# Channel means of a LayerNorm from a tile sum made on GpSimd, and one weight split moved to GpSimd

**Trace summary.** How to read it: one execution, slowest core, us unless ns; L and a number is a source line. 1 busy time by engine, 2 the same in 40 slices (tenths; PEclk the granted TensorE clock), 3 DMA queues, 4 the chain that set the end, 5 groups by cost and what they waited for, 6 DMA issues and landing times.

```text
span 1241.0 us, 26310 instructions
## 1 busy us (share of the span) xinstructions
PE 1234.3 (99%) x9696; PEld 1181.4 (95%) x9696; DVE 851.0 (69%) x1619; ACT 458.1 (37%) x1042; POOL 509.0 (41%) x429
## 2 busy tenths in 40 slices
PE   9999999999999999999999999999999999999999
PEld 9999988888887899999999999999999999999998
DVE  7699898989987756997554646464655564555546
ACT  7212545545556263443232313141323232232320
POOL 0232532332323035235554646464546455545540
PEclk9999999999999999999999999999999999999999
DMA  7225053434437020015252332324251516120213
GB/s 249 80 56 166 27 182 124 147 99 130 149 115 288 21 67 18 1 35 171 69 169 68 129 104 90 117 77 160 60 176 42 194 34 203 34 68 34 68 43 144
DMA packets 60737, 130.47 MB, mean 105 GB/s; under 512 B 15600, under 2 KB 28400, under 8 KB 60144
## 3 DMA queue, kind: packets, MB, share of 16 engines
q1 hardware_dynamic: 55648, 128.90, 31.6%
q10 hardware_dynamic: 5024, 0.68, 0.3%
HBM read 120.09 MB, written 43.28 MB: 132 GB/s over the span
## 4 chain that ended last, share of the span: by engine, by line
PE 97%; DVE 1%; ACT 1%; DMA 0%; issue 0%; POOL 0%; ACTq 0%; DVEq 0%
PE ps L451 29%; PE ps L452 28%; PE ps L453 28%; PE ps L955 2%; PE ps L924 1%; PE ps L990 1%; PE ps L997 1%; PE ps L974 1%; PE ps L920 1%; PE ps L934 1%; PE ps L902 1%; DVE uc L1663 1%; PE ps L1038 1%; PE ps L946 0%; DMA raw<-in_w_stream 0%
## 5 line engine op out<-in xcount | busy, mean ns | idle before, releaser
L700 POOL TENSOR_TENSOR ring<-rawf,ring 128x512 fp32r<-128x512 f32 x184 | 244.2, 1345 | 254.1 <-ACT ring L1557 246.6
L2151 DVE TENSOR_TENSOR y<-ps,y 128x362 f32<-128x362 f32 (+1 forms) x264 | 141.1, 536 | 116.9 <-PE ps L453 116.9
L1557 ACT ACTIVATE ring<-rawf 128x512 fp32r<-128x512 f32 x180 | 106.5, 623 | 267.4 <-PE ps L453 174.7
L1663 DVE SCALAR_TENSOR_TENSOR uc<-uc,small 128x1024 f32<-128x1024 f32 x240 | 192.4, 863 | 0.3
L451 PE MATMUL ps<-ah,ring 128*128 128x364 f32 (+1 forms) x528 | 172.6, 327 | 0.0
L452 PE MATMUL ps<-al,ring 128*128 128x364 f32 (+1 forms) x528 | 172.4, 327 | 0.0
L453 PE MATMUL ps<-ah,ring 128*128 128x364 f32 (+1 forms) x528 | 172.1, 326 | 0.0
L452 PE MATMUL ps<-ml_a,ring 128*128 128x272 f32 x384 | 110.9, 289 | 0.0
L453 PE MATMUL ps<-mh_a,ring 128*128 128x272 f32 x384 | 110.7, 288 | 0.0
L452 PE MATMUL ps<-ml_c,ring 128*128 128x272 f32 x384 | 110.6, 288 | 0.0
L453 PE MATMUL ps<-mh_c,ring 128*128 128x272 f32 x384 | 110.6, 288 | 0.0
(11 more groups left out here) (230 smaller groups left out, 3258.1 us busy)
## 6 DMA issues: line engine op xcount, KB each, us to landing
rawf<-in_w_ffn SPq DMA_DIRECT2D x132, 256.0 KB, 2.8
raw<-in_w_stream SPq DMA_DIRECT2D x26, 512.0 KB, 4.7
skt<-in_kT_c SPq DMA_DIRECT2D x32, 384.0 KB, 5.2
sv<-in_v_c SPq DMA_DIRECT2D x32, 384.0 KB, 4.9
xr<-in_xT SPq DMA_DIRECT2D x8, 544.0 KB, 5.5
out_yT<-y SPq DMA_DIRECT2D x7, 544.0 KB, 2.7
y<-in_xT SPq DMA_DIRECT2D x1, 3264.0 KB, 15.7
out_nv_p<-vn SPq DMA_DIRECT2D x32, 64.0 KB, 1.7
```

The source lines that it names most:

```text
L700: pool.tensor_tensor(ring[:, slot, 1, :], src, ring[:, slot, 0, :].bitcast(F32), ALU.subtract).then_inc(fw_lo, 1)
L1557: act.activation(ring[:, slot_of(j), 0, :], rawf[:, r, :], ACT.Copy).then_inc(fw_hi, 1)
L1663: dve.scalar_tensor_tensor(out=dst, in0=src, scalar=w, in1=dst, op0=ALU.mult, op1=ALU.add).then_inc(s, 1)
L2151: dve.tensor_tensor(y[:, oc, b0:b0 + bn], bank(banks[m % len(banks)], bn), y[:, oc, b0:b0 + bn], ALU.add).then_inc(dn_y, 1)
```

**Timings so far.**

- time, median of 3: 1242.81 us (1242.74 to 1242.86)
- profiled execution: 1242.85 us, its span in the profile 1241.0 us
- TensorE matmul busy: 1234.3 us, 99% of the span
- VectorE busy: 851.0 us, 69%
- ScalarE busy: 458.1 us, 37%
- GpSimd busy: 509.0 us, 41%
- granted TensorE clock: 1.0 of full speed

**Reference program.**

```python
def _layer_norm(x, g, b):
    xf = x.astype(jnp.float32)
    xc = xf - jnp.mean(xf, axis=-1, keepdims=True)
    y = xc * lax.rsqrt(jnp.mean(xc * xc, axis=-1, keepdims=True) + LN_EPS)
    return (y * g.astype(jnp.float32) + b.astype(jnp.float32)).astype(x.dtype)
...
    u = a * jax.nn.sigmoid(g)
    u_ext = jnp.concatenate([conv_left.astype(u.dtype), u], axis=1)
    c = _causal_depthwise(u_ext, conv_w, conv_b)
    c = jax.nn.silu(_layer_norm(c, conv_ln_g, conv_ln_b))
    mix = jnp.concatenate([attn.reshape(N, T, D_ATTN).astype(x.dtype), c.astype(x.dtype)], axis=-1)
    x = x + mix @ w_out
```

**Modification.**

`cs` is a new tile in place of the query tile `qt` of the even pairs. GpSimd adds the channel tiles into it during the last three steps of the third pair: tiles 0 and 1 after the norm operations of step 7 (once the scores of that pair have all been read), tile 2 after those of step 8, and tile 3 in step 9, its first block ahead of the norm operations and the other two behind. The "m" fills multiply the matrix of 1/512 with the one sum instead of with four tiles. The low part of the third output weight tile (`E0 + 2`) goes from VectorE, in step 1 of the last pair, to GpSimd, behind the sums and ahead of `mix_low(0)`. Two more waits keep the order: the high part of weight tile `E0 + 3` waits for the third "m" fill (the tile lies over `cs`), and the low part of `E0 + 3` waits for that of `E0 + 2`.

```diff
--- before.py
+++ after.py
@@ -300,6 +300,7 @@
         mh_c = place(B0 + 1024, "mh_c", [P, 4, TOK], F32R)
         ml_c = place(B0 + 1024 + 4 * ROW, "ml_c", [P, 4, TOK], F32R)
         sq = place(AO0, "sq", [P, 2, CT, 384])
+        cs = place(A0, "cs", [P, TOK])
         rstd_c = place(87040, "rstd_c", [P, TOK])
         ysq = place(Q0, "ysq", [P, KT, 364])
         yn = place(Q0 + KT * 364 * 4, "yn", [P, 3, 364])
@@ -402,6 +403,7 @@
         cv_a, cv_b = sem("conv_prompt"), sem("conv_samples")
         a_hi, a_lo = sem("mix_hi"), sem("mix_lo")
         f_mm, f_ev = sem("fill_mm"), sem("fill_out")
+        n_cs = sem("ln_channel_sums")
         n_xc, n_sq, n_ac, n_rs, n_nm, n_si, n_hi, n_lo = (sem(f"ln_{x}") for x in (
             "centred", "squares", "squares_added", "rstd", "normed", "swish", "hi", "lo"))
         y_in = [sem("residual_in0"), sem("residual_in1")]
@@ -460,6 +462,11 @@
 
             return [(o, w, uc[:, c * UW + u0:c * UW + u0 + w] if u0 is not None else ustate(c, 0, TS))
                     for o, w, u0 in LN_PARTS[b]]
+
+        def ln_sum(b, k):
+
+            o, w, _ = LN_PARTS[b][k]
+            return cs[:, LNB[b][0] + o:LNB[b][0] + o + w]
 
         def like(a, w):
             return a.rearrange("p (b t) -> p b t", t=TS) if w == NS else a
@@ -745,6 +752,36 @@
                 pool.wait_ge(z_tr, 2 * z + 2)
                 pool.tensor_tensor(k_rows, k_rows, kgs[:], ALU.mult).then_inc(z_k, 1)
 
+            def whole(c):
+                return ((cs[:, 0:SEQ], uc[:, c * UW:c * UW + SEQ]), (like(cs[:, SEQ:TOK], NS), ustate(c, 0, TS)))
+
+            def add_channels_0_1():
+
+                pool.wait_ge(cv_a, 2 * TAPS)
+                pool.wait_ge(cv_b, 2 * TAPS)
+                for (total, first), (_, second) in zip(whole(0), whole(1)):
+                    last = pool.tensor_tensor(total, first, second, ALU.add)
+                last.then_inc(n_cs, 1)
+
+            def add_channel_2():
+
+                pool.wait_ge(cv_a, 3 * TAPS)
+                pool.wait_ge(cv_b, 3 * TAPS)
+                pool.wait_ge(n_cs, 1)
+                for total, more in whole(2):
+                    last = pool.tensor_tensor(total, total, more, ALU.add)
+                last.then_inc(n_cs, 1)
+
+            def add_channel(c, b):
+
+                pool.wait_ge(cv_a, (c + 1) * TAPS)
+                pool.wait_ge(cv_b, (c + 1) * TAPS)
+                pool.wait_ge(n_cs, 2)
+                for k, (o, w, v) in enumerate(ln_parts(b, c)):
+                    total = like(ln_sum(b, k), w)
+                    last = pool.tensor_tensor(total, total, v, ALU.add)
+                last.then_inc(n_cs, 1)
+
             def mix_low(k):
 
                 pool.wait_ge(a_hi, k + 1)
@@ -769,8 +806,20 @@
                     mix_low(2)
                     break
                 for s in range(1, NSTEP):
+                    if p == NPAIR - 2 and s == NSTEP - 1:
+                        add_channel(3, 0)
                     qk_norm(z_at(p, s))
                     k_gain(turn_at(p, s))
+                    if p == NPAIR - 2 and s == NSTEP - 3:
+                        pool.wait_ge(d_s, NSTEP * (NPAIR - 1))
+                        add_channels_0_1()
+                    if p == NPAIR - 2 and s == NSTEP - 2:
+                        add_channel_2()
+                    if p == NPAIR - 2 and s == NSTEP - 1:
+                        add_channel(3, 1)
+                        add_channel(3, 2)
+                        pool.wait_ge(w_lo, E0 + 2)
+                        low(E0 + 2)
 
             def ln_rstd(b):
                 b0, w = LNB[b]
@@ -1030,13 +1079,9 @@
                             pe.wait_ge(w_lo, E0 + 3)
                         last = project(fill_bank(f, BLOCKS[m % 3][1]), (0, 1, 2), m // 3, m % 3)
                     elif kind == "m":
-                        pe.wait_ge(cv_a, TAPS * CT)
-                        pe.wait_ge(cv_b, TAPS * CT)
-                        for k in range(len(LN_PARTS[m])):
-                            for c in range(CT):
-                                o, w, v = ln_parts(m, c)[k]
-                                last = pe.matmul(like(fill_bank(f, w, o), w), ones_c[:], v, start=(c == 0),
-                                                 stop=(c == CT - 1))
+                        pe.wait_ge(n_cs, 2 + m + 1)
+                        for k, (o, w, _) in enumerate(LN_PARTS[m]):
+                            last = pe.matmul(fill_bank(f, w, o), ones_c[:], ln_sum(m, k), start=True, stop=True)
                     elif kind == "v":
                         pe.wait_ge(n_ac, (CT - 1) * (m + 1))
                         for k, (o, w) in enumerate(ln_tiles(m)):
@@ -1447,6 +1492,7 @@
                         act.wait_ge(v_st[NPAIR - 2], 16 * NT)
                         act.wait_ge(k_st[0], K_ST[0])
                         act.wait_ge(k_st[1], K_ST[1])
+                        act.wait_ge(f_mm, nth_fill("m", 2) + 1)
                         high(E0 + 3)
                     if s == 4:
                         squares(2)
@@ -1779,7 +1825,7 @@
 
                 h, l = cut_to(n)
                 dve.wait_ge(w_hi, n + 1)
-                if n == N_B + 3:
+                if n in (N_B + 3, E0 + 3):
                     dve.wait_ge(w_lo, n)
                 dve.tensor_tensor(l, raw_of(n)[0], h.bitcast(F32), ALU.subtract).then_inc(w_lo, 1)
 
@@ -1924,8 +1970,6 @@
                     if s == 0:
                         low(E0)
                         low(E0 + 1)
-                    if s == 1:
-                        low(E0 + 2)
                 for j in range(TAPS_STEP.get(n, 0)):
                     tap(done)
                     done += 1
```

**Estimate beforehand.** It took TensorE to bound this stretch: fills save 6.4 us, but GpSimd's chain, 370.2 + 2.9 + 6.1 + 0.5 + 2.5 = 382.2 us, leaves a gain of 1.1 and turns 5.3 into waiting; forecast 1241.6 us, range 1239.4 to 1243.2.

**After the run.** Change in run time: +0.43%.

The kernel became slower: 1248.47 us against 1242.86 us, both the median of 5 executions, ratio 1.0043 with a 95% interval of 1.0032 to 1.0055. That is 5.6 us more. The profiled execution took 1249.16 us with a span of 1247.4 us, and its granted clock averages 0.994 where before it was 1.0.

The account below looks back on a forecast made before the run.

Parts of the forecast that it names:

- 6.4 forecast: Three mean fills on TensorE: with one channel tile in four left they shrink from 8.5 to about 2.1 us, saving 6.4.
- the additions themselves fall into idle time of GpSimd: GpSimd between its norms: additions cost nothing there; only the last channel's parts, about 3 us, precede the weight tile.
- 370.2: Forecast start, in us, of the third weight tile's low part on GpSimd, once VectorE has done the second at 370.15.
- taps and additions slow one another: Rival at VectorE's taps and GpSimd's additions: projection starts 3 us later, 1245.8 us; chance of slower 0.08.
- VectorE as a later limit: VectorE in these steps: loses 1.9 us of work, which was to keep it from being a later limit.
- the time saved in the fills would mostly turn into waiting ahead of the projection: TensorE before the output projection: of 6.4 us saved, 5.3 turn into waiting for GpSimd's low parts.
- 382.3 forecast: Start of the output projection on TensorE: about 382.3 us instead of 383.4, after GpSimd's low parts end at 382.2.
- forecast gain of 1.1 us: TensorE at the output projection: starts at about 382.3 instead of 383.4 us, gaining 1.1 us.
- 2.9 + 6.1: GpSimd's low parts: some 2.9 us for the third weight tile and 6.1 us for two mix tiles.

**Why the prediction was wrong.**

The change was forecast to gain a little, 1241.6 us, with 1243.2 us as the upper end. It made the kernel 5.6 us slower, 1248.5 us.

**The main cause** is that GpSimd's additions run beside VectorE's convolution taps, and the two hold each other up. The last twelve tap instructions took 13.2 us (6.13 + 7.03) instead of 8.6 us (4.32 + 4.26), and the sum of the channels, with all that stands behind it, came more than 3 us late. With the additions made but the fills and the weight tile left as in the kernel before, the time was 1247.7 us, 4.5 us over before, of the change's 5.6. Of these, 3.75 us lie on TensorE's path to the output projection: 2.1 us of standing for the sum, and 1.7 us for one fill that then ran partly at half clock. With the two early additions left out of the change, the time fell by 2.5 us to 1246.0.

Counted on TensorE's path from the first fill to the projection, the 5.6 us of the change can be taken apart. This is an estimate, from start times in its trace and in those of two runs that did the same work at full clock: from the first to the second fill it took 5.3 us for 3.9 (the run without the early additions), from the 48 matmuls to the projection 8.7 for 5.4 (the run with two steps' multiplications on ScalarE, its last wait left out). TensorE stood some 2.1 us for the sum and 4.5 us for two multiplications of VectorE, lost some 4.7 us to the lower clock, and saved 5.8 us by the shorter fills (6.4 forecast). So the slowed taps made the first wait, the multiplications (below) the two longer ones, and the clock fell behind both.

**The step that failed** was "the additions themselves fall into idle time of GpSimd", with which the sum put their cost at nothing. That GpSimd had the time is true: it stood 4.9 to 6.6 us between norms. But VectorE had not; it was busy 78% of 350 to 360 us and all of 360 to 365 us, and its last tap releases the sum. GpSimd's weight tile could therefore start at 374.3 us (0.6 us of earlier lateness taken off) and not at 370.2. The prediction had the right mechanism among its rivals (taps and additions slow one another, the projection 3 us later, 1245.8 us) from one row, a weight tile of 1.92 us beside GpSimd against 1.18 alone. It gave this a small chance and too small a size: the projection came 5.6 us later (the earlier lateness taken off), not 3. The sum was also one-sided: it priced GpSimd's tiles at the slower pace that they have beside VectorE, while VectorE's work stayed at its old one.

**VectorE as a later limit** was ruled out by the prediction, because it had 1.9 us less to do. It was one all the same: two multiplications of 128 columns that normalise the attention probabilities took 4.64 us instead of 0.48 us together, since each waited for the end of one GpSimd operation of 2.4 to 2.5 us. In the kernel before they fitted into a gap of GpSimd between 367.7 and 372.7 us, and a shift on either engine can lose that gap. Put on ScalarE, they no longer held TensorE up and the time fell by 1.7 us (1246.8); put there with the early additions gone too, by 2.3 us (1246.0 to 1243.65). The same loss occurred with the third weight tile's low part back on VectorE (4.90 us, time 1248.8), so it isn't the moved tile that makes it. The moved tile alone changed nothing: 1242.95 us against 1243.21.

**TensorE's clock** was not in the sum at all. TensorE stood in the steps that the change had shortened, and it was granted half clock (1.2 of 2.4 GHz) twice, for 3.4 and for 10.2 us, where before it had full clock all through this stretch. Work on the path then took nearly twice its time (48 matmuls 2.79 us for 1.52); this is the 4.7 us of the estimate above. No run held the clock up with everything else the same, so how much of the loss would be left without its fall stays open. The run with the multiplications on ScalarE shows the effect on a later piece: the projection started 1.2 us late there, its second piece, at half clock in between, 3.1 us late, and the time was 3.6 us over before. In every run in which TensorE stood for the sum or for the multiplications the clock fell behind the wait, with fills of the old length too, and in the one run without such a wait it stayed up; so the fall is put down here to the waits and not to the short fills as such.

**The part that held** is that the time saved in the fills would mostly turn into waiting ahead of the projection, though not for GpSimd's low parts alone. Without the early additions and with the multiplications on ScalarE, the projection started at 383.1 us (383.4 before, 382.3 forecast), and the time was that of before, 1243.65 us against 1243.62. Of 5.8 us saved there, some 1.8 us went into standing for ScalarE's multiplications, 1.7 us into half clock behind that pause and 2.0 us into standing for the third mix tile; 0.3 us were left, and a second fall of the clock behind the last pause took these back. Of the forecast gain of 1.1 us, 0.8 was missing ahead of the projection. GpSimd's weight tile began at 371.6 and not 370.2 us, as the additions behind the last tap took 3.6 us beside VectorE's weight tiles, and the third mix tile waited 1.1 us for its high part from ScalarE. The tiles themselves were 1.6 us quicker than priced (2.4 + 5.0 us for 2.9 + 6.1).

The Trainium skill, "SBUF — State Buffer", section "Who interferes with whom", says that a VectorE instruction with two SBUF inputs contends with a GpSimd instruction that reads SBUF, as its second input comes through a read interface that the two share. It says further that the copy, cast and `tensor_scalar` kind of instruction can take the whole shared pair of ports in a two-port mode, and that of such an instruction and a GpSimd one the first to issue then fully blocks the other until it is done. The trace agrees: the taps (two SBUF inputs) took 13.2 us for 8.6 beside the additions, and each normalising `tensor_scalar` ended only after a GpSimd operation had. In the runs here, VectorE's subtractions that take one input from PSUM kept their time, 1.93 us beside GpSimd and 1.95 without.

**What to carry to other kernels.**

Idle time of GpSimd is only free while VectorE isn't on the path: before moving elementwise work there, ask what VectorE does in the same microseconds and whether its operands both lie in SBUF. A short VectorE operation between two long GpSimd ones cost the length of the GpSimd one here, so look for long tiles on GpSimd just ahead of something small that TensorE waits for. And taking work from TensorE pays only as far as the next thing in its order is ready; what it did not pay came back here as standing time and a lower clock.

**What the runs showed that was not expected.**

Two multiplications over 128 columns took 4.64, 4.90 and 3.38 us in three kernels where GpSimd worked without a pause, and 0.48 us in three others, where they fell into a pause of GpSimd or, once, on the seam between two of its operations.

Single pauses of TensorE of 2.0 and of 1.6 us, each behind a stretch in which it was never idle, were each followed by half clock for about 3.4 us. The first was in the run with the additions made and the fills as before, and lengthened one fill from 2.85 to 4.51 us. The second was in the run without the early additions and with the multiplications on ScalarE. In the kernel before, whose longest pause here was 0.56 us, the clock never fell.
